# The order of groups in an attention output projection: both column tiles of one batch, then both of the other

**Profiler page.** The page is one execution under the profiler, slowest core; times in us unless marked ns, Lnnn a source line. Parts: engine busy times, 40 slices in busy tenths (PEclk is TensorE's granted clock), DMA queues, the critical chain, the costliest instruction groups (busy, mean ns, idle before and its releaser), DMA issues.

```text
span 2058.3 us, 24702 instructions
## 1 busy us (share of the span) xinstructions
PE 2029.4 (99%) x9316; PEld 1676.0 (81%) x9316; DVE 1245.0 (60%) x1687; ACT 937.6 (46%) x1441; POOL 336.8 (16%) x238
## 2 busy tenths in 40 slices
PE   8999999998999999999999999999899999999999
PEld 8988777887888888888888888788788888888887
DVE  5288775578777777634535334549877767753433
ACT  6243586655555545422434532334545555533231
POOL 0022000243232232000102000125232222200000
PEclk9999899999999999999999999999999999999999
DMA  5111000422523322344444311141242332254444
GB/s 172 31 41 31 26 17 1 132 72 62 174 68 87 92 77 77 138 141 150 140 158 117 87 31 42 45 150 42 82 162 77 89 91 69 75 166 140 151 139 174
DMA packets 181165, 196.48 MB, mean 95 GB/s; under 512 B 8000, under 2 KB 135488, under 8 KB 181056
## 3 DMA queue, kind: packets, MB, share of 16 engines
q1 hardware_dynamic: 180912, 194.80, 29.9%
q10 hardware_dynamic: 144, 0.21, 0.0%
HBM read 159.33 MB, written 35.65 MB: 95 GB/s over the span
## 4 chain that ended last, share of the span: by engine, by line
PE 90%; DVE 7%; ACT 2%; issue 1%; DMA 0%; SPq 0%; ACTq 0%; DVEq 0%
PE bank L765 19%; PE bank L767 19%; PE bank L766 19%; PE bank L538 6%; PE bank L539 6%; PE bank L540 6%; PE bank L689 2%; DVE bl L1414 1%; PE bank L640 1%; PE bank L642 1%; PE bank L641 1%; PE bank L717 1%; PE bank L700 1%; PE bank L598 1%; DVE spl L1414 1%
## 5 line engine op out<-in xcount | busy, mean ns | idle before, releaser
L765 PE MATMUL bank<-bh,spl 128*128 128x512 f32 x1064 | 416.7, 392 | 11.1 <-ACT rstd L1161 5.8
L766 PE MATMUL bank<-bl,spl 128*128 128x512 f32 x1064 | 416.1, 391 | 0.0
L767 PE MATMUL bank<-bh,spl 128*128 128x512 f32 x1064 | 416.1, 391 | 0.0
L766 PE MATMUL bank<-hid_l,down_h 128*128 128x512 f32 x704 | 274.0, 389 | 0.0
L767 PE MATMUL bank<-hid_h,down_l 128*128 128x512 f32 x704 | 274.0, 389 | 0.0
L765 PE MATMUL bank<-hid_h,down_h 128*128 128x512 f32 x704 | 274.0, 389 | 0.0
L1414 DVE TENSOR_TENSOR hid_l<-hid_w,hid_h 128x1024 fp32r<-128x1024 f32 x88 | 107.8, 1225 | 269.3 <-ACT hid_h L1297 269.3
L765 PEld LDWEIGHTS bank<-bh,spl 128*128 128x128 f32 x1064 | 201.0, 189 | 55.4 <-ACT rstd L1161 6.7
L767 PEld LDWEIGHTS bank<-bh,spl 128*128 128x128 f32 x1064 | 200.9, 189 | 42.0
L766 PEld LDWEIGHTS bank<-bl,spl 128*128 128x128 f32 x1064 | 200.8, 189 | 41.8
L1297 ACT ACTIVATE hid_h<-hid_w 128x1024 fp32r<-128x1024 f32 x88 | 93.2, 1060 | 297.6 <-DMA down_w<-w_down 297.6
(11 more groups left out here) (209 smaller groups left out, 3771.0 us busy)
## 6 DMA issues: line engine op xcount, KB each, us to landing
raw<-w_up SPq DMA_DIRECT2D x88, 512.0 KB, 5.3
hid_w<-hidden_kept SPq DMA_DIRECT2D x88, 512.0 KB, 3.4
hidden_kept<-hidden SPq DMA_DIRECT2D x88, 256.0 KB, 2.3
down_w<-w_down SPq DMA_DIRECT2D x88, 256.0 KB, 3.8
x_kept<-x SPq DMA_DIRECT2D x16, 512.0 KB, 6.7
x<-x_kept SPq DMA_DIRECT2D x16, 512.0 KB, 8.9
gws<-w_in SPq DMA_DIRECT2D x32, 256.0 KB, 3.2
qws<-w_qkv SPq DMA_DIRECT2D x12, 512.0 KB, 3.8
```

The lines of the kernel that those rows point to most:

```text
L765: mm(out, wh, ah, start=first, stop=False, skip_group_check=True)
L766: mm(out, wh, al, start=False, stop=False, skip_group_check=True)
L767: return mm(out, wl, ah, start=False, stop=last, skip_group_check=True)
```

**Starting point.**

- time, median of 3 runs: 2063.72 us (2053.82 to 2068.1)
- time of the profiled execution: 2060.13 us
- its span: 2058.3 us
- busy: TensorE (PE): 2029.4 us, 99%
- busy: weight loads (PEld): 1676.0 us, 81%
- busy: VectorE (DVE): 1245.0 us, 60%
- busy: ScalarE (ACT): 937.6 us, 46%
- busy: GpSimd (POOL): 336.8 us, 16%
- output projection, first to last matmul: 340.6 to about 414.6 us

**Reference program.**

```python
o = concatenate(heads of three dilated groups)         # (512, 768) for each batch
x = x + o.reshape(B, S, ATTN_WIDTH) @ w_o              # w_o: (768, 1024)
x = x + conv_gated_ffn(rmsnorm(x, ffn_norm_g[0]), ...)  # the next stage
```

**Patch.** In each pair, group r (0 to 3) was column tile q = r // 2 of batch s = r % 2. Now it is q = r % 2 of batch s = r // 2. TensorE, VectorE, ScalarE and GpSimd follow the new order; the refill of a weight buffer stands behind the group of batch 1 that uses it, so behind r = 2 and r = 3 (before: behind r = 1 and r = 3). The second group of the first pair is moved from behind the wait for the last attention output to a place ahead of the last unit's values. The stores of x and the next stage's waits count tiles in the new order.

```diff
@@ SyncE: stores of x
-                        sp.wait_ge(x_nat, 2 * m + 2)
+                        sp.wait_ge(x_nat, 4 * (m // 2) + 3 + m % 2)
@@ TensorE
             def wo_group(j, r):
-                q, s = r // 2, r % 2
+                q, s = r % 2, r // 2
                 if s == 0:
                     pe.wait_ge(wt_split, j * 2 + (WT_WO + q + 1))
                 resid_group(j * 4 + (DN_WO + r), 4 + (DN_WO + r) % 4, owh[:, q], owl[:, q], actP, s, KO)
...
                     wo_group(0, 0)
+                if n == NUNIT + 1:
+                    wo_group(0, 1)
 
             pe.wait_ge(o_lo, 2 * NS * 4)
-            for r in range(1, 4):
+            for r in range(2, 4):
                 wo_group(0, r)
...
-                                pe.wait_ge(xg_lo, xg0 + (4 if k < 2 else 2 * k + s + 1))
+                                done = 4 * (k // 2) + 2 * s + k % 2 + 1 if layer == 0 else 4 if k < 2 else 2 * k + s + 1
+                                pe.wait_ge(xg_lo, xg0 + done)
@@ ScalarE
             def wo_body(j, split):
-                for q in range(2):
-                    for s in range(NS):
-                        r = 2 * q + s
-                        resid_x(j * 4 + (DN_WO + r), j * 2 + q, s, actQ, G_FFN, j * 4 + (8 + r),
-                                j * 4 + (SQ_1 + r), s)
-                    if split:
+                for r in range(4):
+                    s, q = r // 2, r % 2
+                    resid_x(j * 4 + (DN_WO + r), j * 2 + q, s, actQ, G_FFN, j * 4 + (8 + r),
+                            j * 4 + (SQ_1 + r), q)
+                    if split and s == 1:
                         act.wait_ge(wt_ld[q], j * 16 + 16 * (WT_WO // 2 + 2))
-                        act.wait_ge(dn_mm, j * 4 + (DN_WO + 2 * q + 2))
+                        act.wait_ge(dn_mm, j * 4 + (DN_WO + r + 1))
                         A(owh[:, q], ows[:, q], ACT.Copy).then_inc(wt_hi, 1)
@@ VectorE
             def wo_body(j, split):
                 for r in range(4):
-                    q, s = r // 2, r % 2
+                    q, s = r % 2, r // 2
                     early = r == 3 and not split
                     if early:
-                        resid_lo(j * 2 + 1, 0, actQ, G_FFN, j * 4 + (8 + 2))
+                        resid_lo(j * 2, 1, actQ, G_FFN, j * 4 + (8 + 2))
                     dve.wait_ge(dn_mm, j * 4 + (DN_WO + r + 1))
 
                     if r >= 2:
                         dve.wait_ge(x_nat, j * 4 + (r - 1))
-                    V.tensor_tensor(xsum[:, s], bank[:, 4 + (DN_WO + r) % 4], tile(x, j * 2 + q, s), ALU.add) \
+                    V.tensor_tensor(xsum[:, q], bank[:, 4 + (DN_WO + r) % 4], tile(x, j * 2 + q, s), ALU.add) \
                         .then_inc(dn_ev, 1)
                     if r >= 1 and not early:
-                        resid_lo(j * 2 + (r - 1) // 2, (r - 1) % 2, actQ, G_FFN, j * 4 + (8 + r - 1))
+                        resid_lo(j * 2 + (r - 1) % 2, (r - 1) // 2, actQ, G_FFN, j * 4 + (8 + r - 1))
                     if split and s == 1:
                         dve.wait_ge(wt_hi, j * 2 + (WT_WO + q + 3))
                         lo(owl[:, q], ows[:, q], owh[:, q]).then_inc(wt_split, 1)
@@ GpSimd: the sums of squares, in the new order
```

More of the change, by code:

```diff
@@ L1991, in ffn @@
                         s_sum(j + 1, kind, after)
-            for s in range(NS):
-                add(SQ_1 + s, 0, s, sq[:])
-            by_tile(SQ_1)
+            for r in range(4):
+                add(SQ_1 + r, r % 2, r // 2, sq[:])
+            with pool.Fori(1, KD // 2) as j:
+                for r in range(4):
+                    add(j * 4 + (SQ_1 + r), 1, r // 2, sq[:])
             ffn(0)
```

**Effect.** Slower: a run takes 0.58% more time than it did.

The changed kernel is slower: 2068.87 us median of 20 runs (2065.72 to 2077.65), against 2057.45 us (2053.82 to 2068.1) for the kernel before in as many runs. The ratio is 1.0058, 95% interval 1.0045 to 1.0071, so about +11.9 us (9 to 15); the two medians alone are 11.4 us apart.

A forecast was written before the change was run, and what follows sets the result against it. The prediction took TensorE, busy for 99% of the span, as the bound. Exposed refills of +9.7 us and -1.3 us for half the low clock saved summed to +8.4 us, giving 2072 us, range 2061 to 2083.

The forecast's parts named there:

- The main cause: Output projection: each weight buffer is free for 4.0 us instead of 8.0, so its 5.6 us refill sticks out by 1.6 us.
- 6 x 1.6 = 9.7 us for the waits: Output projection: two exposed refills in each of three pairs, 1.6 us each, about +9.7 us.
- the second buffer's refill is late too: Output projection: VectorE takes up the next residual only behind the subtraction, delaying the second buffer's refill by as much again.
- half of the old low clock saved: Behind the wait for the last attention output: low clock loses some 2.5 us and may not come; half counted, -1.3 us.
- The wait itself: TensorE's wait for the last attention output: 2.8 us, stays because it comes behind the last attention values.
- The rest of the sum: Stage behind the output projection: starts from the same last tile, with no time added or saved.
- The other side: Strongest way to end not slower: refill's slack found by earlier ScalarE copying and the clock stays up, giving 2061 us.

**Why the prediction was right.**

**The main cause, as forecast.** The prediction said that the new order leaves each weight buffer free for one group of matmuls instead of two, and that its refill (a chain over VectorE and ScalarE of 5.6 us) then sticks out of a group of 4.0 us. That is the measured cause. In the changed kernel TensorE waits 6.3 us for the weight's low part, in four waits; the kernel before has none. With ScalarE's copy of the next weight put ahead of its other work on the group's tile, and all else of the change kept, these waits vanished and the time fell from 2068.87 to 2056.2 us, level with the kernel before. The old order with one buffer's refill put off by a group got slower by 7.4 us (4 to 11), by three waits of 2.0 us.

**The size.** Forecast were 6 x 1.6 = 9.7 us for the waits. (The group of 4.0 us was read from 90 matmuls in 20 us, a count that takes in those that only reach into the window; from start to start a group takes 4.1 us.) The new order without the moved group shows six waits of 1.1 to 1.9 us, 8.6 us in all. On top of each idle time stands a restart: across one wait of the changed kernel the starts lie 385.09 - 382.83 = 2.26 us apart where 0.23 is the rule, so 2.03 us are lost for 1.86 of idle time, and the next start is 0.33 us behind instead of 0.23. That makes about 0.27 us more for each wait, and some 10.2 us for six. The prediction also said that VectorE takes up the next group's residual only behind the subtraction, so that the second buffer's refill is late too. That was read rightly: the next residual starts at 384.88, just when the late subtraction ends (384.95).

**What was missed: a low clock takes the second wait's place.** The prediction had no new stretch of low clock. The changed kernel has two, each behind a wait of 1.9 us: the granted clock falls to 0.50 (1.2 GHz) for about 3.4 us, which costs 1.7 us. But the slowed group takes 5.8 us instead of 4.1 and so covers the second buffer's refill, whose wait would have cost about 1.1 + 0.27 = 1.4 us (an estimate from the second wait of the first pair, 1.1 us, with no low clock ahead of it). Hence only four waits, and a net price of about 0.3 us for each stretch. Added up: 6.3 us of waits, 4 x 0.27 = 1.1 of restarts, 2 x 1.7 = 3.4 of low clock, together 10.8, against 85.0 - 74.0 = 11.0 us by which the projection grew. The rest lies ahead of these waits: from the projection's first matmul to the first one behind the last attention output it took 14.26 us (338.17 to 352.43) instead of 9.83 (340.61 to 350.44), so the moved group added 4.4 us there, where a group takes 4.1.

The Trainium skill, page "TensorE: Matmul & The Clock Gate", section "HAM oscillation — how this bites in real kernels", tells of a loop that waits for its loads between its groups of matmuls and falls back to the low clock at every one of them. This case shows it in part, with other waits and not at every one: two of the changed kernel's four waits for weights were followed by 0.50, and none of six in the new order without the moved group. The same page's section "Wait — 56ns, not 53.3ns?" gives 426.7 ns from start to start for 512 columns at the low clock and 215.7 at the high one. The trace agrees at the low clock (0.42 us from 386.31 to 386.73) and differs at the high one: 51 starts take 11.56 us from 391.34 to 402.90, which is 227 ns each. Here the measurement decides; in this projection weights are loaded for every matmul, and whether that makes the difference was not tried.

**The term that failed: half of the old low clock saved.** The prediction credited the moved group with 1.3 us, since wide matmuls would stand closer ahead of the wait for the last attention output. They do, and the stretch came all the same: 0.50 from 352.4 to 358 us, as long as before (from 350.4 to about 356). The wait itself stayed at 2.8 us, as forecast. Without the moved group the new order took 1.0052 of the time before (1.0035 to 1.0068), with it 1.0058 (1.0045 to 1.0071): the moved group is worth nothing that these runs can show. In the profiles it costs about 0.3 us (4.4 against 4.1, above; and with the weight's copy put first the projection still takes 74.3 us against 74.0). With the term left out the forecast would have been +9.7 us instead of +8.4, nearer to the measured 11.9 (9 to 15).

**The rest of the sum.** That the next stage would not notice held: 145.4 us in both kernels.

**The time as such was met partly by luck.** The forecast of 2072 us was +8.4 on a median of three runs, 2063.72 us; twenty runs of the kernel before have a median of 2057.45. The start was 6.3 us too high and the difference some 3 us too low, and the two errors partly cancel in 2072 against the measured 2068.87. What the runs bear out is the difference and its cause.

**The other side.** The prediction named one way to end not slower: the refill's slack found by an earlier copy. That mechanism is real but was not in the change; with the copy put first on top of the change the kernel took 2056.2 us.

**What to carry to other kernels.**

When the order of groups over a set of buffers is changed, count for each buffer the time from its last use to the next use, and lay the whole refill chain against it, with all that stands ahead of the refill in each engine's own order; the free time here fell from two groups of 4.1 us to one, against a chain of 5.6 us. The buffer count and the work were unchanged, and the busy times hardly showed it (TensorE 2.8 us more, the other engines within 0.8). If the chain is too long, first move the refill's step ahead of work that nothing waits for so soon: with that one move the chain fell to 2.2 us and the new order cost nothing that the times show (2056.2 us against 2057.33).

**What the runs showed of the hardware that was not expected.**

A low clock does not follow a wait of one length each time. Behind the same 2.8 us wait for the last attention output the granted clock was 0.50 from 352.4 to 358 us in the changed kernel, but 1.00 over the 12 us behind it in the old order with the first buffer's refill put off by a group.

Part of the spread between executions goes with a stretch of low clock ahead of the projection. In the profiled execution of the new order without the moved group, its longest (2077.57 us), the granted clock lay between 0.50 and 0.57 from 225 to 265 us; in the changed kernel's (2068.82 us) it was 0.52 until 235 and 0.80 until 245 us. The projection started at 349.9 us in the one and at 338.2 in the other, 11.7 us apart, with the same instructions ahead of it. What makes such a stretch long or short was not tried.

The subtraction of a weight's low part took 1.39 to 1.41 us in five of the changed kernel's six refills of the pairs, where it started right behind ScalarE's copy (the first took 0.96), and 0.95 in all of them where the copy came first and had been done for longer. What makes the difference was not tried.
